# One hybrid mixer and mixture-of-experts layer: the way to the first expert, the last two experts and the first transposes rearranged

## The chip, the core and the metric

The kernel runs on one core of a Trainium2 chip. The time is the device time of one execution in microseconds (us). A profiled execution also has a span, from its first to its last instruction.

## The reference

256 tokens of width 1024 in float32 pass one layer. First a mixer: RMS norm, a projection to retention heads (4 of 128) and forgetting-attention heads (8 of 64), both kinds of attention, an output projection, added to the input. Then a mixture of experts, and a closing norm:

```python
h = h + mix @ w_out                                  # mixer
xs = rms_norm(h, norm_ffn_g)
logits = xs @ w_router + b_router                    # 32 experts
top_val, top_idx = lax.top_k(logits, 4); gates = softmax(top_val)
# for each expert e, on the tokens that picked it:
h1 = xb @ w1[e] + b1[e]                              # 1024 -> 2048
y = clamped_swiglu(h1) @ w2[e] + b2[e]               # 1024 -> 1024
out[token] += y * gate
return rms_norm(h + out, norm_final_g)
```

All 32 experts have tokens, so each expert's weights are read once: w1 is 8 MiB and w2 4 MiB, 384 MiB in all.

## The kernel before, in words

**Tiling.** Tokens stand in two tiles of 128, called tile 0 and tile 1 (`t`), the width in 8 blocks of 128 (`k`). PSUM has 8 banks. In the mixer each use of a bank is a named group of the list `GROUPS`, with the engine that reads it (`act` ScalarE, `dve` VectorE); TensorE counts `psum_full` up in the order of that list, the readers count `freed`.

**Start.** SyncE (SP) issues both tiles of x, four quarters of the first weight chunk (`fq`), constants and further chunks. TensorE transposes tile 0 and tile 1 (`uT00`, `uT01`, `uT10`, `uT11`, four blocks each); ScalarE copies the first group of each tile with the norm's gain as scale, VectorE the second; then come the projections.

**Router.** After the output projection (`out_chunk`, PE L735) VectorE adds each half of h (`add_mix`, L1355). Each tile then has: ScalarE's sum of squares, the root (a square root on ScalarE and one Newton step in small VectorE operations, L1176 to L1182), transposes of h, partial logits by groups of 32 columns (L778), their sum (L786), the best four of 32 (`pick`, L1380 to L1392). `stay_awake` (L805) issues 24 bfloat16 matmuls whose result nobody reads. Five small matmuls count each pick's position among its expert's tokens (L812 to L816); VectorE makes slot numbers of them and, per expert, a selection matrix `sel` (L1429).

**Split.** The normed h (`u`, with the gain in it, L1365) is split into three bfloat16 parts (`u_parts`). For tile 0 the last part is a GpSimd subtraction (L564), for tile 1 a VectorE one (L1541). A gather for an expert is 48 matmuls (3 parts, 2 tiles, 8 blocks, PE L826) of the parts with `sel`; ScalarE copies the result to `xT` (`read_xT`), one buffer.

**Experts.** 64 slots each. `first_layer` (L848) does 8 blocks of w1, with the gather for the next expert after block 5 and the addition of the last expert's result (`combine`, L835) in two parts; VectorE and ScalarE do the SwiGLU; `turn_act` and `turn_gates` transpose; `output_bias` and `second_layer` (L911) follow. The order on TensorE is first layer of expert i+1, then second layer of expert i.

**Weights.** A ring in SBUF holds two w1 and one w2. SP waits for a semaphore per piece (`w1_used` every two blocks, `h_ready` at a layer's end, `w2_used`, `y_done`) and issues the next load into the freed piece: w1 of 8 MiB in halves, for the third expert and the last two in quarters; w2 in halves, for the last expert in quarters, into the free half of the ring. The loads of the first two experts are issued during the mixer as its areas come free. After the last expert: `turn_act`, first `combine`, bias, second `combine`, `turn_gates`, then the last second layer, its two combines, and the closing norm in VectorE, ScalarE and GpSimd, with four stores.

## Time and profile before

| what | value |
|---|---|
| median of 3 runs | 1091.43 us (1089.14 to 1091.8) |
| the profiled execution | 1087.6 us |
| its span | 1085.8 us |
| TensorE matmul busy | 1018.0 us (94%) |
| VectorE busy | 282.9 us (26%) |
| ScalarE busy | 132.2 us (12%) |
| GpSimd busy | 17.6 us (2%) |
| bytes moved | 427.85 MB, mean 394 GB/s |
| mean granted TensorE clock | 0.992 |

The page divides the span into 40 slices of 27.1 us. A matmul's busy time includes pipelining, so the 94% alone doesn't say which engine sets the time; the chain of waits and the transfer rates do. In the rows PE is TensorE, PEld its weight loads, DVE VectorE, ACT ScalarE, POOL GpSimd, SP SyncE; a q behind a name is its instruction queue. An f32 matmul stands as two instructions. x24 means that 24 instructions are merged in one row, whose length is from the first start to the last end.

### The profile page before, as it was taken

What the parts mean: (1) busy time and instruction counts of PE and PEld (TensorE: products, weight loads), DVE (VectorE), ACT (ScalarE), POOL (GpSimd) and SP (SyncE); (2) the same over time, 40 slices, a digit from 0 to 9 for tenths busy, and PEclk for the clock granted to TensorE, in tenths of its full rate; (3) what the DMA queues carried; (4) which work ended last, traced back from release to release, by engine and by line L of the source; (5) the groups of instructions that cost most, each with busy time, mean ns of one, the idle gap of its engine ahead of it and who ended that gap; (6) DMA issues with size and microseconds to landing.
All of it is one profiled execution on the core that took longest, in us unless ns stands there. A gap on an engine that the chain in (4) does not pass through costs nothing.

```text
span 1085.8 us, 14240 instructions
## 1 busy us (share of the span) xinstructions
PE 1018.0 (94%) x5956; PEld 422.3 (39%) x5956; DVE 282.9 (26%) x561; ACT 132.2 (12%) x258; POOL 17.6 (2%) x28
## 2 busy tenths in 40 slices
PE   7999999999999999999999999999999999999995
PEld 6865554333333333333333333333333333333321
DVE  3374343122221222222222221122222222222223
ACT  1123132000000000000010000000000000000012
POOL 0120000000000000000000000000000000000000
PEclk9999999999999999999999999999999999999998
DMA  9942696999999999999999999999999999999993
GB/s 346 373 121 116 271 420 276 403 433 433 428 435 430 429 433 429 430 405 431 426 430 438 426 426 442 426 425 430 430 434 429 432 434 426 442 426 423 426 425 125
DMA packets 32472, 427.85 MB, mean 394 GB/s; under 512 B 5056, under 2 KB 5504, under 8 KB 14816
## 3 DMA queue, kind: packets, MB, share of 16 engines
q1 hardware_dynamic: 31520, 425.18, 92.6%
q0 software_dynamic: 768, 2.25, 0.8%
q8 instruction: 18, 0.29, 0.1%
q10 hardware_dynamic: 160, 0.07, 0.0%
q14 instruction: 6, 0.05, 0.0%
HBM read 426.42 MB, written 1.05 MB: 394 GB/s over the span
## 4 chain that ended last, share of the span: by engine, by line
PE 52%; DMA 45%; SPq 1%; issue 1%; DVE 1%; ACT 0%; DVEq 0%
DMA ring<-in_w_exp_in 28%; PE psum L848 17%; DMA ring<-in_w_exp_out 16%; PE psum L911 13%; PE psum L598 5%; PE psum L593 4%; PE psum L826 3%; PE psum L735 3%; PE psum L835 2%; PE psum L882 1%; PE psum L584 1%; PE psum L805 0%; DMA const<-in_table 0%; PE psum L864 0%; PE psum L890 0%
## 5 line engine op out<-in xcount | busy, mean ns | idle before, releaser
L848 PE MATMUL psum<-ring,state 128*64 128x512 f32 x2048 | 479.2, 600 | 33.8 <-DMA ring<-in_w_exp_in 32.1
L848 PEld LDWEIGHTS psum<-ring,state 128*64 128x64 f32 x2048 | 136.8, 136 | 301.4 <-issue 259.1
L911 PE MATMUL psum<-ring,state 128*64 128x512 f32 x1024 | 227.1, 593 | 13.4 <-DMA ring<-in_w_exp_out 13.3
L1452 DVE TENSOR_TENSOR acc<-acc,psum 128x1024 f32<-128x1024 f32 x64 | 78.1, 1221 | 485.2 <-PE psum L835 485.2
L985 ACT ACTIVATE state<-psum 128x512 f32<-128x512 f32 (+1 forms) x136 | 70.9, 545 | 834.0 <-PE psum L882 554.8
L911 PEld LDWEIGHTS psum<-ring,state 128*64 128x64 f32 x1024 | 72.3, 137 | 157.8 <-issue 132.3
L1457 DVE TENSOR_SCALAR state<-psum 128x512 f32<-128x512 f32 x32 | 22.2, 692 | 209.8 <-PE psum L848 209.8
L835 PE MATMUL psum<-state 64*128 64x512 f32 x256 | 72.0, 640 | 0.7 <-ACT state L985 0.7
L826 PEld LDWEIGHTS psum<-sel,state 128*128 128x128 bf16 x1536 | 53.7, 118 | 25.4 <-issue 25.4
L826 PE MATMUL psum<-sel,state 128*128 128x64 bf16 x1536 | 57.1, 198 | 0.0
L598 PE MATMUL psum<-ring 128*128 128x256 f32 x256 | 56.2, 380 | 0.7 <-ACT ring L985 0.7
L598 PEld LDWEIGHTS psum<-ring 128*128 128x128 f32 x256 | 48.3, 190 | 8.3 <-ACT ring L985 1.0
L593 PE MATMUL psum<-ring 128*128 128x512 f32 x96 | 41.5, 592 | 0.0
L835 PEld LDWEIGHTS psum<-state 64*128 64x128 f32 x256 | 19.3, 184 | 51.2 <-issue 49.4
L735 PE MATMUL psum<-ring,state 128*128 128x512 f32 x64 | 28.4, 594 | 0.0
L882 PEld LDWEIGHTS psum<-const,state 128*128 128x128 f32 x128 | 17.9, 210 | 26.0 <-issue 26.0
L593 PEld LDWEIGHTS psum<-ring 128*128 128x128 f32 x96 | 18.2, 190 | 22.2 <-issue 22.0
L882 PE MATMUL psum<-const,state 128*128 128x128 f32 x128 | 24.0, 310 | 0.0
L1459 DVE TENSOR_SCALAR state<-psum 128x512 f32<-128x512 f32 x32 | 22.1, 692 | 5.3 <-PE psum L848 5.3
L1465 DVE TENSOR_TENSOR state<-state 128x512 f32<-128x512 f32 x32 | 22.1, 692 | 2.3 <-ACT state L1101 1.2
L1461 DVE SCALAR_TENSOR_TENSOR state<-state 128x512 f32<-128x512 f32 x32 | 22.1, 692 | 1.1
L1101 ACT ACTIVATE state<-state 128x512 f32<-128x512 f32 x32 | 19.9, 623 | 1.1 <-DVE state L1457 1.1
(189 smaller groups left out, 340.7 us busy)
## 6 DMA issues: line engine op xcount, KB each, us to landing
ring<-in_w_exp_in SPq DMA_DIRECT2D x58, 4096.0 KB, 29.5
ring<-in_w_exp_out SPq DMA_DIRECT2D x62, 2048.0 KB, 19.9
ring<-in_w_exp_in SPq DMA_DIRECT2D x12, 2048.0 KB, 27.4
ring<-in_w_in SPq DMA_DIRECT2D x6, 2048.0 KB, 15.5
ring<-in_w_out SPq DMA_DIRECT2D x2, 2048.0 KB, 11.8
ring<-in_w_exp_out SPq DMA_DIRECT2D x4, 1024.0 KB, 28.7
ring<-in_w_in SPq DMA_DIRECT2D x4, 512.0 KB, 7.2
state<-in_table SPq DMA_DIRECT2D x1, 1028.0 KB, 15.0
```

Source lines behind the costliest of these rows:

```text
L593: ins = mm(bank(f"{name}{t}"), uT[:, k, t * P:(t + 1) * P], chunk_ap(name)[:, k, :], start=(k == 0), stop=(k == KC - 1))
L598: return mm(bank(f"{name}{m // 2}")[:, (m % 2) * SEQ:(m % 2 + 1) * SEQ], chunk_ap(name)[:, k, m * P:(m + 1) * P], uT[:, k, :], start=start ...
L735: ins = mm(bank(f"out{2 * t + n}"), mixT[:, t, OUT_ORDER[j], :], w2[:, j, n * NW:(n + 1) * NW], start=(j == 0), stop=(j == KC - 1))
L826: ins = mm(psum[:, XT, k * SLOTS:(k + 1) * SLOTS], u_parts[:, s, t, rows], sel[:, t, :], start=(n == 0), stop=(n == 5))
L835: ins = mm(psum[:, at + half, :], cab[rows, t, :], y[rows, :], start=True, stop=True)
L848: ins = mm(psum[half * 64:half * 64 + 64, H0 + n, :], xT[:, k, :], w1[slot][:, k, cols], start=(k == 0), stop=(k == KC - 1))
L882: ins = nc.tensor.transpose(psum[:, AT, j * P:(j + 1) * P], sg[:, j:NW:W2_ROWS], ident)
L911: ins = mm(psum[half * 64:half * 64 + 64, Y, :], lhs, weights[:, k, half * NW:(half + 1) * NW], start=False, stop=(k == KC - 1))
L985: return act_i(o, i, ACT.Copy, scale=scale)
L1452: v.tensor_tensor(acc[:, t, :], acc[:, t, :], psum[:, at:at + 2, :].rearrange("p b n -> p (b n)"), ALU.add).then_inc(comb_added, 1)
L1457: v.tensor_scalar(gm, psum[:, H0, :], LIMIT, None, ALU.min).then_inc(gm_ready, 1)
L1459: v.tensor_scalar(lc, psum[:, H1, :], LIMIT, -LIMIT, ALU.min, ALU.max).then_inc(lc_ready, 1)
```

## The change

Three parts, made together.

**Start.** VectorE first sets `sel` to zero; TensorE multiplies it with itself 36 times into a bank that is used later, before the first transposes. The transposes go group by group (`uT00`, `uT10`, `uT01`, `uT11`); ScalarE copies tile 0, VectorE tile 1. The first projection waits for the first two groups and, ahead of block 4, for the other two.

**Way to the first expert.** The output projection of tile 1 is done half by half of its columns, with transposes and logits of tile 0 and the first four transposes of tile 1 between. Tile 1's logits are direct f32 matmuls of the transposed h with the router (`second_logits`), with 10, 12 and 28 waking matmuls before, between and after; its sum of squares is made in two halves. `u` has no gain any more: the gain stands permuted in `g_perm` (a new small load) and is multiplied in by VectorE when it reads the gather into `xT`, which has two buffers now and is no longer ScalarE's to read. The parts of u are made in halves of 512 columns, the top part by taking the upper 16 bits; GpSimd has none of it, and loads only the final gain, earlier. One-hot and `picked` are made for both tiles at once. The gather runs part by part, and the first one waits for each part's half by itself. 13 waking matmuls stand before it. The gates are made after the first two reads of gathers are under way. For the third expert, the first two blocks of w1 are two loads, the first released by block 0 alone (`first_tile_used`).

**Last two experts.** w2 of expert 30 comes in quarters. The turns and the bias of expert 31 are issued ahead of block 6 of expert 30's second layer, into another bank (`XT`) and other buffers; the two combines of expert 30 stand ahead of blocks 2 and 4 of expert 31's second layer.

```diff
-    [("gT", "dve"), ("uT00", "act"), ("uT01", "dve"), ("uT10", "act"), ("uT11", "dve")]
+    [("gT", "dve"), ("uT00", "act"), ("uT10", "dve"), ("uT01", "act"), ("uT11", "dve")]
...
-    "xT": (5120, 512), "gm": (5632, 512), "lc": (6144, 512), "sg": (6656, 512),
+    "xT": (5120, 1024), "gm": (6144, 512), "lc": (6656, 512),
...
+            sp.dma_start(g_perm[:, :].rearrange("p (j b) -> p j b", j=W1_LOADS),
+                         norm_ffn_g[0].rearrange("(j p b) -> p j b", j=W1_LOADS, b=W1_ROWS)).then_inc(router_in, 16)
...
-                for q in range(4):
+                for n in range(2):
+                    if n == 0:
+                        sp.wait_ge(first_tile_used, r + 1)
+                    else:
+                        sp.wait_ge(w1_used, 3 * i0 + 1)
+                    sp.dma_start(w1[0][:, n, :], w_exp_in[0, 2, n:W1_ROWS * P:W1_ROWS, :]).then_inc(w1_third_in[n], 16)
+                for q in range(1, 4):
...
-                reload_w2(i0 + EXPERTS - 2, EXPERTS - 2)
+                sp.wait_ge(w2_used, i0 + EXPERTS - 2)
+                for q in range(2):
+                    load_w2_quarter(EXPERTS - 2, w2, q, w2_late_in)
+                sp.wait_ge(y_done, i0 + EXPERTS - 2)
+                for q in range(2, 4):
+                    load_w2_quarter(EXPERTS - 2, w2, q, w2_late_in)
...
-            pool.dma_start(gain, norm_ffn_g[0:1, :].to_broadcast([P, DM])).then_inc(gains_in, 16)
-            pool.wait_ge(parts_ready, 1)
-            nc.gpsimd.tensor_tensor(u_parts[:, 2, 0, :], u[:, 0, :], u_parts[:, 1, 0, :], ALU.subtract) \
-                .then_inc(split_done, 1)
-            pool.wait_ge(u_ready, TT)
             pool.dma_start(gain, norm_final_g.rearrange("(a d) -> a d", a=1).to_broadcast([P, DM])).then_inc(gains_in, 16)
...
+            pe.wait_ge(zeros_ready, 1)
+            for _ in range(FIRST_WAKING):
+                mm(bank("fq1")[:, 0:P], sel[:, :, :], sel[:, :, :], start=True, stop=True)
...
-            for t in range(TT):
-                pe.wait_ge(x_in[t], 16)
-                for g in range(2):
+            for g in range(2):
+                for t in range(TT):
+                    pe.wait_ge(x_in[t], 16)
                     transposes(f"uT{t}{g}", [acc[:, t, k * P:(k + 1) * P] for k in range(4 * g, 4 * g + 4)])
...
             for j in range(4, KC):
-                out_chunk(j, 1)
-                if j == KC - 3:
-                    turn_h(0)
-                if j == KC - 2:
-                    part_logits(0)
-            sum_logits(0)
-            turn_h(1)
-            part_logits(1)
-            sum_logits(1)
+                out_half(j, 1, 0)
+                if j == 5:
+                    turn_h("hT00", 0, "out0", 0, 4)
+                if j == 6:
+                    turn_h("hT01", 0, "out1", 4, 4)
+            for j in range(4, KC):
+                out_half(j, 1, 1)
+                if j == 4:
+                    free_bank(pe, "part0")
...
+                if j == 5:
+                    turn_h("hT10", 1, "out2", 0, 4)
...
+            for k in range(4):
+                second_logits(k)
+            stay_awake(10)
+            turn_h("hT11", 1, "out3", 4, 2)
+            turn_h("hT12", 1, "out3", 6, 2)
+            stay_awake(12)
+            for k in range(4, KC):
+                if k % 2 == 0:
+                    hT_read(f"hT1{k // 2 - 1}")
+                ins = second_logits(k)
+            ins.then_inc(psum_full, 1)
+
+            stay_awake(28)
+            pe.wait_ge(picked_ready, 1)
...
+                for s in range(3):
+                    for k in range(KC):
+                        if split and k % 4 == 0:
+                            pe.wait_ge((top_ready, mid_ready, low_ready)[s], (2, 3, 3)[s] + k // 4)
...
+                    if k == 0 and eager:
+                        ins.then_inc(first_tile_used, 1)
...
+                def turn_last():
+                    turn_act(i)
+                    output_bias(i, XT)
+                    turn_gates(i)
...
+                second_layer(i - 1, w2, w2_late_in, r + 1, between=((KC - 2, turn_last),))
+                second_layer(i, w2_last, w2_last_in, r + 1, last_actT, XT, ((2, combine_first), (4, combine_second)))
...
-            stay_awake()
-            pe.wait_ge(parts_ready, 3)
-            pe.wait_ge(split_done, TT)
+            stay_awake(13)
             rounds(pe, one_round)
...
+            add_mix(1, 1)
+            best_experts(0)
+            dve.wait_ge(psum_full, full("hT12"))
+            v.tensor_copy(hT[:, 6:8, P:SEQ], bank("hT12")[:, 0:2 * P].rearrange("p (j t) -> p j t", j=2)) \
+                .then_inc(freed["dve"], 1)
+            dve.wait_ge(sq_done, 3)
+            then(v.tensor_scalar(ss[:, TT + 1:TT + 2], ss[:, TT + 1:TT + 2], 1.0 / DM, RMS_EPS, ALU.mult, ALU.add))
...
+            refined_roots(H_ROOTS + 1)
+            dve.sem_inc(late_root_ready, 1)
+            best_experts(1)
...
+            late_rests(0)
...
+            def read_xT(g, buf):
+
+                dve.wait_ge(gath_done, g + 1)
+                v.tensor_tensor(xT[:, buf, :, :], psum[:, XT, :].rearrange("p (k s) -> p k s", k=KC),
+                                g_perm[:, :].rearrange("p (k a) -> p k a", a=1).to_broadcast([P, KC, SLOTS]), ALU.mult) \
+                    .then_inc(xT_ready, 1)
...
                 hidden_bias(0)
-                select_after(i0 + 1, 1)
+                read_xT(i0, 0)
+                select(1)
+                if isinstance(r, int):
+                    gates_by_expert()
+                read_xT(i0 + 1, 1)
+                select(2)
                 swiglu(i0)
```

## Rows read from the trace of the kernel before

**Rows 1.** Page, section 2: GB/s in 40 equal slices of the span.

```profile
GB/s 346 373 121 116 271 420 276 403 433 433 428 435 430 429 433 429 430 405 431 426 430 438 426 426 442 426 425 430 430 434 429 432 434 426 442 426 423 426 425 125
```

**Rows 2.** Chain of waits, 140 to 300 us: start us, length us, what.

```profile
289.10 24.47 DMA ring<-in_w_exp_out
```

**Rows 3.** Windows: each engine's busy us (count), then granted clock, DMA share, GB/s.

```profile
158.00:159.00 1.00, 0.66 (x8) 0.20 (x8) 0.90 (x4) 0.22 (x1) 0.00 (x0) 0.50 1.03 442
...
169.00:171.00 2.00, 2.00 (x12) 0.81 (x10) 0.00 (x0) 0.00 (x0) 0.00 (x0) 1.00 0.00 0
...
190.00:200.00 10.00, 10.00 (x92) 4.97 (x88) 0.00 (x0) 0.00 (x1) 0.00 (x0) 1.00 1.03 413
...
200.00:210.00 10.00, 10.00 (x50) 3.47 (x50) 3.93 (x10) 2.58 (x5) 0.00 (x0) 1.00 0.94 385
...
600.00:700.00 100.00, 92.58 (x546) 33.13 (x544) 21.28 (x38) 7.76 (x15) 0.00 (x0) 1.00 1.00 430
```

**Rows 4.** Timeline of SyncE's queue: start us, length us, queue, line, loads.

```profile
171.32 12.94 SPq L422 DMA_DIRECT2D ring<-in_w_exp_in  x4
...
191.85 10.56 SPq L416 DMA_DIRECT2D ring<-in_w_exp_in  x2
```

**Rows 5.** Timeline, start-up: start, length, engine, line, operation [idle before, releaser].

```profile
1.63 0.35 SPq L392 DMA_DIRECT2D acc<-in_x  x1
...
2.02 1.97 SPq L395 DMA_DIRECT2D ring<-in_w_in  x4
...
5.00 3.31 PE L584 MATMUL psum<-const,acc 128*128 128x128 f32 x16
...
7.08 2.40 DVE L1193 TENSOR_SCALAR ring<-psum,g_cols 128x128 f32<-128x128 f32 x8 [1.72 <-PE psum L584]
...
9.06 10.63 PE L598 MATMUL psum<-ring 128*128 128x256 f32 x48 [0.75 <-ACT ring L985]
```

**Rows 6.** Issues from 1.9 to 2.1 us: count, KB each, us to landing.

```profile
acc<-in_x SPq DMA_DIRECT2D x1, 512.0 KB, 4.2
...
ring<-in_w_in SPq DMA_DIRECT2D x1, 512.0 KB, 6.0
```

**Rows 7.** Timeline from 145 to 175 us.

```profile
149.51 1.04 PE L584 MATMUL psum<-const,acc 128*128 128x128 f32 x8
...
152.77 1.98 PE L735 MATMUL psum<-ring,state 128*128 128x512 f32 x4
...
158.32 0.16 DVE L1182 TENSOR_TENSOR inv_root<-inv_root,root_t 128x1 f32<-128x1 f32 x1
...
159.56 2.75 PE L805 MATMUL psum<-before_h,ident_h 128*128 128x128 bf16 x24
...
160.99 0.37 DVE L1390 TENSOR_REDUCE picked<-state 128x32 bf16<-128x128 f32 x1
...
163.08 0.42 DVE L1429 TENSOR_SCALAR sel<-const,slot_of 128x64 bf16<-128x64 f32 x2
...
163.68 1.23 DVE L1541 TENSOR_TENSOR state<-state 128x1024 bf16<-128x1024 f32 x1
...
165.00 1.74 PE L826 MATMUL psum<-sel,state 128*128 128x64 bf16 x48
...
167.64 7.09 PE L848 MATMUL psum<-ring,state 128*64 128x512 f32 x32 [0.89 <-ACT state L985]
```

**Rows 8.** Timeline of the end, TensorE and SyncE's queue.

```profile
1033.45 1.86 SPq L429 DMA_DIRECT2D ring<-in_w_exp_out  x4
...
1051.87 3.65 PE L911 MATMUL psum<-ring,state 128*64 128x512 f32 x16
...
1056.68 3.65 PE L911 MATMUL psum<-ring,state 128*64 128x512 f32 x16 [1.15 <-DMA ring<-in_w_exp_out]
...
1063.85 7.09 PE L911 MATMUL psum<-ring,state 128*64 128x512 f32 x32
```

**Rows 9.** Issue at 1034.9 us: KB, us to landing.

```profile
ring<-in_w_exp_out SPq DMA_DIRECT2D x1, 1024.0 KB, 31.7
```

More of the change, by code:

```diff
@@ L264, in build, with top_half @@
         u_parts = area("u_parts").bitcast(BF16).rearrange("p (s t d) -> p s t d", s=3, t=TT)
+        top_of_u = area("u").bitcast(BF16).rearrange("p (t d two) -> p t d two", t=TT, two=2)[:, :, :, 1]
+        part_area = area("u_parts").rearrange("p (s t n) -> p s t n", s=3, t=TT)
+        early_rest = [part_area[:, 1 + n, 1, :] for n in range(2)]
+        late_rest = [area("rest")[:, n * NW:(n + 1) * NW] for n in range(2)]
+        squares = part_area[:, 0, 1, :]
+        def top_half(words):
+            return words.bitcast(BF16).rearrange("p (n two) -> p n two", two=2)[:, :, 1]
         bias = area("bias")
@@ L312, in build @@
         w2_in = [sem(f"w2_in{j}") for j in range(W2_LOADS)]
+        w2_late_in = [sem(f"w2_late_in{q}") for q in range(4)]
         w2_last_in = [sem(f"w2_last_in{q}") for q in range(4)]
@@ new lines, in stay_awake, with second_logits @@
+            def stay_awake(n):
+                for _ in range(n):
+                    mm(bank("hT10")[:, 0:P], ident_h[:, :], before_h[:, :], start=True, stop=True)
+            def second_logits(k):
+                return mm(bank("logits1")[:, 0:EXPERTS], hT[:, k, P:SEQ], w_rt[:, k, :], start=(k == 0), stop=(k == KC - 1))
+            pe.wait_ge(freed["act"], drained("part0"))
+            free_bank(pe, "logits0")
+            mm(bank("logits0")[:, 0:EXPERTS], partial[:, :], stack, start=True, stop=True).then_inc(psum_full, 1)
@@ L829, in gather, with combine, first_layer @@
                 ins.then_inc(gath_done, 1)
-            def combine(t, at):
+            def combine(t, at, gate=cab):
                 for half in range(2):
                     rows = slice(half * SLOTS, (half + 1) * SLOTS)
-                    ins = mm(psum[:, at + half, :], cab[rows, t, :], y[rows, :], start=True, stop=True)
+                    ins = mm(psum[:, at + half, :], gate[rows, t, :], y[rows, :], start=True, stop=True)
                 ins.then_inc(comb_done, 1)
-            def first_layer(i, slot, landed, times, added=None, turned=None, following=True):
+            def first_layer(i, slot, landed, times, starts=None, added=None, turned=None, following=True, eager=False):
@@ L901, in output_bias, with second_layer @@
                 ins.then_inc(row_y_used, 1)
-            def second_layer(i, weights, landed, times):
+            def second_layer(i, weights, landed, times, hidden=actT, at=Y, between=()):
                 pe.wait_ge(actT_ready, i + 1)
                 for k in range(KC):
+                    for ahead_of, work in between:
+                        if k == ahead_of:
+                            work()
                     if k % (KC // len(landed)) == 0:
@@ L994, in square_roots, with scaled_uT @@
                 act_i(root_sqrt[:, cols], root_of[:, cols], ACT.Sqrt).then_inc(seed_ready, 1)
[L996 to L1000 removed]
+            def scaled_uT(g):
+                eng.wait_ge(psum_full, full(f"uT0{g}"))
+                for j in range(4):
+                    k = 4 * g + j
+                    ins = copy(uT[:, k, 0:P], bank(f"uT0{g}")[:, j * P:(j + 1) * P], scale=g_cols[:, k:k + 1])
                 ins.then_inc(freed["act"], 1)
@@ L1085, in _, with read_hT @@
-            eng.wait_ge(rest_ready, 2)
-            copy(u_parts[:, 1, 1, :], u[:, 1, :]).then_inc(parts_ready, 1)
+            def read_hT(name, first, n):
+                t = int(name[2])
+                eng.wait_ge(psum_full, full(name))
+                copy(hT[:, first:first + n, t * P:(t + 1) * P],
+                     bank(name)[:, 0:n * P].rearrange("p (j t) -> p j t", j=n)).then_inc(freed["act"], 1)
+            eng.wait_ge(freed["dve"], drained("out1"))
+            act_i(u[:, 0, :], acc[:, 0, :], ACT.Square, accum_out=ss[:, TT:TT + 1]).then_inc(sq_done, 1)
@@ new lines, in _ @@
+            square_roots(H_ROOTS)
+            read_hT("hT00", 0, 4)
+            read_hT("hT01", 4, 4)
+            eng.wait_ge(early_u_ready, 1)
+            copy(u_parts[:, 0, 0, :], top_of_u[:, 0, :]).then_inc(top_ready, 1)
+            read("part0", partial[:, :], bank("part0")[:, 0:P])
+            for n, cols in enumerate(HALVES):
+                eng.wait_ge(early_rest_ready, n + 1)
+                copy(u_parts[:, 1, 0, cols], top_half(early_rest[n])).then_inc(mid_ready, 1)
+            read_hT("hT10", 0, 4)
```

373 lines of the change are left out of this document (184 added, 189 removed), and 3 rows, old and new, of the table GROUPS.

## The prediction

> **What bounds the kernel now.** I read the page's transfer rates first, then the chain of waits, then windows. From the ninth slice on the weights stream at some 430 GB/s, with holes before it [rows 1]. In the chain everything up to 289.1 us is TensorE; from there on loads of expert weights end the waits [rows 2]. Between 600 and 700 us TensorE is busy 92.6 of 100 us while the stream is full at 430 GB/s [rows 3]: the stream is the bound. So the end is the last moment at which the stream stood empty, plus the bytes left at a fixed rate, plus what follows the last byte. The stream is empty at 169 to 171 us, runs at 413 GB/s from 190 to 200 and at 385 from 200 to 210 [rows 3], against 430 a loss of 0.4 and 1.0 us in those two. These holes are closed by TensorE: the third expert's load is issued at 171.32, when the first layer has used its first two of eight blocks, the fourth's at 191.85 [rows 4]. Hence three places count: whatever brings TensorE's first expert layer (167.64) forward moves the whole stream; what only starts the stream earlier within that stretch does not; and what follows the last byte counts in full.
>
> **Start-up.** TensorE takes 16 transposes in 3.31 us from 5.00, about 0.21 each, and the first projection begins at 9.06, waiting for ScalarE's copy of the last tile-1 group [rows 5]. Later eight such transposes take 1.04 us, 0.13 each [rows 7]. After the change the two groups that the first four k blocks need come first and go to two engines. Tokens of tile 1 land at 1.63 + 4.2 = 5.8 us [rows 5, 6]. Four transposes then take 0.5 (at the later pace) to 0.8 (at the early one), and VectorE needs half of its 2.40 us for eight copies, 1.2 [rows 5]: ready at 7.6 to 8.0. But the first quarter of the weights is issued at 2.02 and lands 6.0 later, at 8.0 [rows 5, 6]. So the projection starts at about 8.05: **1.0 us gained**, at either pace. Bounds: 0.6 (waking matmuls overrun the identity by some tenths, tile 1 late), 1.1. The 36 waking matmuls cost 36 x 0.115 = 4.1 us at most, by 24 in 2.75 [rows 7]; TensorE has nothing else from about 1 to 5 us. From there to 152 us TensorE is busy without a wait for a transfer, so the microsecond passes through.
>
> **From the output projection to the first expert layer**, on the clock of before. TensorE's last output matmul ends at 152.77 + 1.98 = 154.75 [rows 7]. The new order puts four transposes more ahead of it (about 0.4 us, beside a little less waiting): 155.05. The mixer sum of the last quarter is added by 155.85 (an add is some 0.7 us: half of the 1.23 of a 1024-wide one [rows 7] and latency). TensorE meanwhile does logits and 10 waking matmuls, then two pairs of transposes, at about 157.3. VectorE copies the second pair by 157.85, and only then starts the root: two small operations, ScalarE's square root, five small ones, 1.7 us in all: 159.55. Before, the root ended at 158.32 + 0.16 = 158.48 [rows 7]; this part loses 1.1. Picking takes 0.8; one-hot and reduction are now one pair over both tiles, 0.43 + 0.51. Picked at 161.4, where before it was 160.99 + 0.37 = 161.36 [rows 7]: **equal**. Bounds for the small f32 matmuls, whose 32 columns stand in no long row, are 0 and 0.13 each (a transposition's price): logits of four blocks are eight of them, so at most 1.0 us, which I take.
> Then it gains. Before, the position matmuls waited behind 24 waking ones until 159.56 + 2.75 = 162.3 [rows 7]; now TensorE is through its 28 waking ones at about 160.5 (28 at half of 0.115 us, 1.6, since the row of 24 lies in the stretch at 1.2 GHz [rows 3]) and waits for the picks: positions ready at 161.85. VectorE first does a half subtraction, which ends at 162.1, then slots and the first selection: 163.0, against 163.08 + 0.42 = 163.5 [rows 7]. Three half subtractions (0.7 each) follow, to 165.15; before, the last whole one ended at 163.68 + 1.23 = 164.9 [rows 7]. This is where the part without GpSimd is: its subtraction of tile 0 becomes two of VectorE's halves, which lie in its idle time before 155 us. The gather of 48 matmuls, 1.74 us, began after that [rows 7]. Now it goes by split part, 40 of 48 run while VectorE subtracts, and it ends at 165.45, not 166.74. VectorE's multiplied copy (0.7, after three small operations) ends at 166.4; TensorE starts at 166.5 against 167.64 [rows 7]: **1.1 us gained**. Ends: -0.3 (the root chain 0.7 later and each subtraction with latency) and 1.8 (wakes and gather never in the way).
> Costed at nothing: the 16-byte pieces of the permuted gain on SP's queue ahead of the output weights and the v and gate chunks (TensorE's projections from 9.06 on hide them; without that cover their issue time); the final gain's load, issued earlier on GpSimd's queue, and the dropped gain load (neither has a waiter near). VectorE takes 32 more copies of 0.7 us, one per expert, each before the layer that needs it, while TensorE runs a second layer of about 7 us [rows 8]; only if VectorE were late by more than that would 0.7 us per expert show. Behind VectorE's wait for each gather stand the next selection and the SwiGLU, due two blocks later. The exponentials' table and the gates now come after the first copy, under the first layer.
>
> **The third expert's eager load.** The first block alone is released, half of 3.68 us (167.64 to 171.32) or 1.8 us before [rows 4, 7]. Yet its last quarter still waits for the whole first layer, and the fourth expert's load (191.85) for TensorE's second. The stream then waits 1.8 us longer at those gates. I take **0**; bounds 0 and 1.8. The rule that speaks otherwise is in the Trainium skill, "DMA: Bandwidth & Descriptors", Rules for kernel authors: issue a load early and wait late, so that its fixed cost overlaps. By it the 1.8 us would come on top; by the row of 385 GB/s, which shows a gate still open at 200 us, they do not.
>
> **The last two experts.** TensorE does four blocks of the last but one's second layer by 1051.87 + 3.65 = 1055.5, waits for the second half until 1056.68, then does the rest, the turns, the two combinations and the bias with short waits, and begins the last second layer at 1063.85, which takes 7.09 [rows 8]. The last quarter of weights lands at about 1034.9 + 31.7 = 1066.6 (the fourth of four issues from 1033.45 on, spread over 1.86) [rows 8, 9]; from 1056.65 that is 2.5 per quarter. By quarters, blocks 4 and 5 have landed at 1054.2 and run to 1057.25. The turns and bias (about 1.2) fill the wait: 1058.45; blocks 6 and 7: 1060.2; the last layer with two combinations between its blocks (1.06 each): 1060.2 + 6.95 + 2.1 = 1069.25, and its last quarter, due at 1066.6, is needed at 1067.5. Before, 1070.94. **1.7 us gained**. If the quarters land later, the end is landing + 1.75: the gain falls to nothing only with the last quarter at 1069.2. Bounds: 1.0 and 2.5. The closing norm moves along unchanged.
>
> **Sum.** 1.0 + 1.1 + 0 + 1.7 = 3.8 us. The profiled execution took 1087.6 us (span 1085.8, 1.8 around it): 1083.8 after. The median of the runs is 1091.43, 3.8 above the profiled one, and the same difference gives **1087.6 us**. A measurement of this kernel can tell about 0.3% from no change, 3.3 us: the sum lies just beyond it.
>
> **Rivals.** *The eager load pays*: stream and TensorE shift together, 5.6 us, 1085.8. For it: the stream is empty at 171; against it: the gates above. Chance 0.12.
> *The new middle gives nothing*, since VectorE, with the root after its copy of the last transposes, becomes the bound of the picks and of the first layer: 2.7 us, 1088.7. For it: the 1.1 us lost at the root. Chance 0.15.
> *The clock falls*, the rival that ends slower. At 158 to 159 us the granted clock is 0.50, 1.2 GHz, after a stretch of transposes and narrow matmuls with waits between them [rows 3]. In the new order TensorE waits about 1 us for the picks and 0.5 for the selection. If the clock falls there, or before the 28 waking matmuls, these take 1.5 us more and delay the positions, and every microsecond of the first layer at 1.2 GHz costs half of one. It turns the sum negative once the first layer runs 4.7 us at the low level; with 6.6 us, a loss of 4.8 in all, 1092.4. Against it: TensorE idles 7.4 in 100 us at 600 to 700 with the clock at 1.00 [rows 3], that is one wait of over two us per expert, and waking matmuls now stand between the transposes. Chance 0.12, of which 0.05 ends slower.
> *It doesn't do what it says* (warming needless, quarters hidden by another wait): only the reorder of the start, 1.0, 1090.4. Chance 0.06.
> The forecast, 2.9 to 4.8 us of gain, has 0.55, four in five of it above 3.3. Faster by over 0.3%: 0.55 x 0.75 + 0.12 + a little = 0.55; within: 0.40; slower: 0.05. The range takes in the eager load with its noise and the fallen clock's cheaper half: 1084.2 to 1090.8.
>
> **What would show it.** Right: first projection at 8.0 to 8.2 us; first expert layer 2.1 us earlier (165.5); stream first refilled 4 us earlier, but the fourth expert's load only 2.1 earlier and less than 413 GB/s in the ten microseconds before it; the wait inside the last but one second layer gone; last second layer ending 3.8 earlier. Wrong: a granted clock under 1 after 159 us, picks later than 160.4, or a stream without holes at 190 to 205.

## The result, and the profile after

The changed kernel takes **1084.2 us** (median of four runs, 1083.58 to 1086.48); beside it the kernel before took 1090.91 (1089.14 to 1091.8). The ratio is 0.9949 with an interval of 0.9934 to 0.9963: faster, by some 5.6 us or half a percent (the medians alone say 6.7). The profiled execution took 1083.58 us with a span of 1081.8, so 4.0 us less of span than before.

Start-up, timeline of TensorE (start, length, engine, line, operation, count, idle before and releaser), answers to [rows 5]:

```profile
5.24 2.35 PE L609 MATMUL psum<-const,acc 128*128 128x128 f32 x16
8.05 10.60 PE L623 MATMUL psum<-ring 128*128 128x256 f32 x48 [0.46 <-DVE ring L1262]
```

The first projection starts at 8.05 where it was 9.06.

The way to the first expert, timeline of TensorE and VectorE, answers to [rows 7]:

```profile
158.03 0.16 DVE L1249 TENSOR_TENSOR inv_root<-inv_root,root_t 128x1 f32<-128x1 f32 x1
...
159.61 0.60 DVE L1465 TENSOR_REDUCE picked<-state 128x64 bf16<-128x256 f32 x1
...
160.27 0.19 PE L858 MATMUL psum<-picked,before_h 128*128 128x32 bf16 x1 [0.98 <-DVE picked L1465]
...
161.69 0.98 PE L873 MATMUL psum<-sel,state 128*128 128x64 bf16 x24 [0.39 <-DVE sel L1495]
...
162.95 0.99 PE L873 MATMUL psum<-sel,state 128*128 128x64 bf16 x24 [0.28 <-ACT state L1047]
...
163.98 0.69 DVE L1501 TENSOR_TENSOR state<-psum,g_perm 128x512 f32<-128x512 f32 x1 [0.22 <-PE psum L873]
...
164.93 7.09 PE L896 MATMUL psum<-ring,state 128*64 128x512 f32 x32 [0.99 <-DVE state L1501]
```

The first expert layer starts 2.71 us earlier (164.93, before 167.64); 1.01 of that came from the start, 1.70 from this stretch. The gather runs in two stretches while VectorE still makes parts.

SyncE's queue, answers to [rows 4], and the chain of waits, answers to [rows 2]:

```profile
166.89 2.04 SPq L500 DMA_DIRECT2D ring<-in_w_exp_in  x2
172.04 9.51 SPq L441 DMA_DIRECT2D ring<-in_w_exp_in  x3
189.14 10.54 SPq L435 DMA_DIRECT2D ring<-in_w_exp_in  x2
```

```profile
286.37 24.48 DMA ring<-in_w_exp_out
```

The first load is issued 4.4 us earlier (166.89, before 171.32), the fourth expert's only 2.71 (189.14, before 191.85), and in the chain TensorE hands over to the loads 2.73 us earlier. Windows (each engine's busy us, then granted clock, DMA share, GB/s), answers to [rows 3]:

```profile
169.00:171.00 2.00, 2.00 (x13) 0.73 (x10) 0.00 (x0) 0.00 (x0) 0.00 (x0) 1.00 1.01 422
190.00:200.00 10.00, 10.00 (x90) 4.77 (x88) 2.34 (x5) 1.50 (x3) 0.00 (x0) 1.00 1.04 419
200.00:210.00 10.00, 10.00 (x48) 3.30 (x46) 2.28 (x7) 0.60 (x1) 0.00 (x0) 1.00 0.98 395
...
600.00:700.00 100.00, 92.59 (x585) 33.81 (x582) 24.65 (x44) 6.30 (x12) 0.00 (x0) 1.00 1.00 430
```

In the ten microseconds ahead of the fourth expert's load, 179 to 189, the stream ran at 397 GB/s. The empty stretch at 169 to 171 is gone, 419 and 395 GB/s stand where 413 and 385 stood, and from 600 on nothing has changed. The tail, timeline of TensorE, answers to [rows 8]:

```profile
1048.85 5.32 PE L967 MATMUL psum<-ring,state 128*64 128x512 f32 x24
1054.10 0.75 PE L932 MATMUL psum<-const,sg 128*128 128x128 f32 x4
...
1055.48 3.65 PE L967 MATMUL psum<-ring,state 128*64 128x512 f32 x16
1059.07 1.13 PE L882 MATMUL psum<-state 64*128 64x512 f32 x4
...
1063.05 3.65 PE L967 MATMUL psum<-ring,state 128*64 128x512 f32 x16
```

From the first block of the last but one's second layer to the end of the last one it takes 1066.70 - 1048.85 = 17.85 us, without a wait; before, 1070.94 - 1051.87 = 19.07. So the tail gives 1.22, and 1.01 + 1.70 + 1.22 = 3.93 us is the 4.0 of the two spans. (The last but one's second layer starts 3.02 us earlier, 0.31 more than the first expert layer did; the last one ends 4.24 earlier, and 0.24 of that is gone again by the end of the span. The two nearly cancel.)

### The profile page after: what moved, and what is told of

Same layout as the page of the kernel before. It is cut to its first block, busy times and chain, and to the rows that moved or that the text cites. A ratio compares the mean times of both kernels' runs of the same rounds, so it can differ in the third digit from the quotient of the medians.

```text
span 1081.8 us, 14284 instructions
## 1 busy us (share of the span) xinstructions
PE 1020.7 (94%) x6005; PEld 424.6 (39%) x6005; DVE 300.4 (28%) x596; ACT 118.9 (11%) x233; POOL 15.2 (1%) x26
## 4 chain that ended last, share of the span: by engine, by line
PE 58%; DMA 39%; DVE 1%; issue 1%; SPq 1%; ACT 0%; DVEq 0%
DMA ring<-in_w_exp_in 25%; PE psum L896 21%; PE psum L967 14%; DMA ring<-in_w_exp_out 14%; PE psum L623 5%; PE psum L618 4%; PE psum L882 3%; PE psum L873 3%; PE psum L764 3%; PE psum L932 1%; PE psum L609 1%; PE psum L914 0%; PE psum L940 0%; PE psum L951 0%; PE psum L640 0%
## 5 line engine op out<-in xcount | busy, mean ns | idle before, releaser
L1047 ACT ACTIVATE state<-psum 128x512 f32<-128x512 f32 (+1 forms) x104 | 51.7, 528 | 798.2 <-PE psum L932 560.8
L1501 DVE TENSOR_TENSOR state<-psum,g_perm 128x512 f32<-128x512 f32 x32 | 22.1, 692 | 89.7 <-PE psum L873 89.7
L932 PEld LDWEIGHTS psum<-const,sg 128*128 128x128 f32 x128 | 17.9, 209 | 26.0 <-issue 26.0
L618 PEld LDWEIGHTS psum<-ring 128*128 128x128 f32 x96 | 18.2, 190 | 22.2 <-issue 22.0
L1167 ACT ACTIVATE sg<-state 128x512 f32<-128x512 f32 x32 | 20.2, 630 | 48.8 <-DVE state L1525 48.8
L932 PE MATMUL psum<-const,sg 128*128 128x128 f32 x128 | 24.0, 310 | 0.0
## 6 DMA issues: line engine op xcount, KB each, us to landing
ring<-in_w_out SPq DMA_DIRECT2D x2, 2048.0 KB, 11.4
```

The source lines that it names most:

```text
L618: ins = mm(bank(f"{name}{t}"), uT[:, k, t * P:(t + 1) * P], chunk_ap(name)[:, k, :], start=(k == 0), stop=(k == KC - 1))
L932: ins = nc.tensor.transpose(psum[:, AT, j * P:(j + 1) * P], sg[:, j:NW:W2_ROWS], ident)
L1047: return act_i(o, i, ACT.Copy, scale=scale)
L1501: v.tensor_tensor(xT[:, buf, :, :], psum[:, XT, :].rearrange("p (k s) -> p k s", k=KC), g_perm[:, :].rearrange("p (k a) -> p k a", a=1).to ...
```

## The experiments

Each kernel below was timed in several rounds beside the kernel before on the same chip. Where runs are compared in time, "by the medians" takes the difference of two medians, and "by the ratios" the difference of two ratios to the kernel before, times 1090 us; each ratio has an interval of some 1.5 us to either side. Where a cause is looked for, the traces are used. The three groups ran on three chips. The four of the first group ran beside a kernel before of 1089.64 us, the second group beside 1090.29, the third beside 1089.59.

To compare the streams of two kernels I summed the transfer rates over windows of 2 us and noted when 380, 370, ... MB were left to move; the difference to the kernel before is called the **lead** of the stream. With the marks shifted by 1 MB single entries change by up to 0.7 us, so differences of a few tenths say nothing. "About at" is the time in the changed kernel, "one waking" the second run with one waking matmul. In us:

| MB left | about at | changed | fourth in quarters | that, no eager load | that, expert 13 ahead | old order, waking | one waking |
|---|---|---|---|---|---|---|---|
| first layer's start | | 2.7 | 2.1 | 1.7 | 1.3 | 2.3 | 1.1 |
| 380 | 174 us | 4.3 | 3.7 | 1.8 | 3.0 | 4.2 | 2.6 |
| 370 | 199 us | 2.7 | 3.7 | 2.6 | 2.7 | 2.6 | 1.5 |
| 250 | 478 us | 2.9 | 4.0 | 3.1 | 3.4 | 2.6 | 0.8 |
| 240 | 503 us | 2.8 | 3.2 | 3.4 | 4.8 | 1.5 | -0.8 |
| 100 | 828 us | 2.9 | 3.3 | 3.6 | 4.8 | 1.6 | -0.7 |

### First group: parts taken away, and one gate

**The changed kernel again**, no edit.

> The changed kernel itself, on the same chip as the next three, as their base. In its first trace the first expert layer starts at 164.93 us, the stream's last hole is near 203, the last second layer ends at 1066.7. Sum of the parts by the traces: 4.0 us under the kernel before. If the 5.6 us of the medians are real, the ratio comes out near 0.995 again; if they were noise of the stream, near 0.9963.

1083.74 us, ratio 0.9948 (0.9934 to 0.9963), span 1081.5. The yardstick of this group.

**Without the eager load.**

```diff
-                    if n == 0:
-                        sp.wait_ge(first_tile_used, r + 1)
-                    else:
-                        sp.wait_ge(w1_used, 3 * i0 + 1)
+                    sp.wait_ge(w1_used, 3 * i0 + 1)
```

> Only the eager load is undone: both loads of the third expert's first two blocks wait for block 1. Theory (gates): 0 us against the changed kernel; the stream is refilled 1.8 us later, but the fourth expert's load is issued at the same 189 us and the rate of 180 to 190 us rises from 374 to some 420 GB/s. Rival (the eager load pays): 1.8 us slower.

1084.42 us, ratio 0.9949 (0.9936 to 0.9963), against 0.9948: no difference that the intervals show. SyncE's queue:

```profile
170.23 0.80 SPq L497 DMA_DIRECT2D ring<-in_w_exp_in  x2
...
190.76 10.56 SPq L435 DMA_DIRECT2D ring<-in_w_exp_in  x2
```

This execution started its first layer late, at 166.55. It did not wait for x: although its 36 waking matmuls had run, its transposes took 3.67 us (2.35 in the changed kernel) and its first projections 11.04 (10.60):

```profile
5.77 3.67 PE L606 MATMUL psum<-const,acc 128*128 128x128 f32 x16
9.24 11.04 PE L620 MATMUL psum<-ring 128*128 128x256 f32 x48
```

Reckoned from the first layer the load goes out 3.7 us later, against 2.0 in the changed kernel (166.89 - 164.93), and the next gate 24.2 us later, as there. The gates swallow the eager 1.7 us. The leads say the same: without the eager load 1.1 us at the first layer's start and 1.3 at 250 and at 100 MB left, in the changed kernel run again 2.3, then 2.5 and 2.3. The times alone would not settle it, as the medians differ by 0.7.

**The fourth expert's w1 in quarters**, each released by its own two blocks.

```diff
-                reload_w1(i0 + 3, 3, 1)
+                for q in range(4):
+                    if q < 3:
+                        sp.wait_ge(w1_used, 3 * (i0 + 1) + q + 1)
+                    else:
+                        sp.wait_ge(h_ready[1], i0 + 2)
+                    load_w1_quarter(3, 1, q, ...)
...
```

> The changed kernel with one addition: the fourth expert's first weights come in quarters, each released by two used blocks of the second expert's first layer, where two halves waited for four. Theory (gates): the holes at 187 to 190 and 200 to 210 us close (they hold about 300 of 430 GB/s over 3 us and 395 over 10 us, 0.9 + 0.8, and the eager load's 1.8 is in them), so the end comes 2 to 3 us earlier. Rival (the stream does not lose there, or loses it again later): 0.

1082.36 us, ratio 0.9928 (0.9914 to 0.9942), 1.4 us under the changed kernel of its group by the medians, 2.2 by the ratios; the intervals just overlap. Windows:

```profile
190.00:200.00 10.00, 10.00 (x92) 4.81 (x90) 1.74 (x5) 1.04 (x3) 0.00 (x0) 1.00 1.02 433
200.00:210.00 10.00, 10.00 (x50) 3.41 (x48) 2.87 (x7) 1.06 (x2) 0.00 (x0) 1.00 1.00 424
```

The holes that [rows 3] shows there are closed, and the lead between 380 and 370 MB is kept (3.7, 3.7) where the changed kernel lost 1.6 of its 4.3. So these gates are what held the stream. But part of it went again at about 484 us, where I had expected nothing (0.8 in the table, 0.5 as an average over the marks on either side).

**The tail of before**: halves, and the turns, bias and combinations between the two second layers again.

```diff
...
-                second_layer(i - 1, w2, w2_late_in, r + 1, between=((KC - 2, turn_last),))
-                second_layer(i, w2_last, ..., last_actT, XT, ((2, combine_first), (4, combine_second)))
+                second_layer(i - 1, w2, w2_late_in[0:2], r + 1)
+                turn_act(i)
+                combine_first()
+                output_bias(i, XT)
+                combine_second()
+                turn_gates(i)
+                second_layer(i, w2_last, w2_last_in, r + 1, last_actT, XT)
```

> The changed kernel with the end of before: the last but one w2 in halves, the turns after that layer, both combines and the bias ahead of the last second layer. By the traces the new end is worth 1.2 us (from the start of the last but one second layer to the end of the last: 17.85 against 19.07). Theory: 1.2 us slower than the changed kernel. Rival (the prediction's 1.7): 1.7. Rival (hidden by the stream's last quarter): 0.

1085.58 us, ratio 0.9967 (0.9954 to 0.998): 1.8 us slower than the changed kernel by the medians, 2.1 by the ratios, and the wait is back.

```profile
1049.48 3.65 PE L968 MATMUL psum<-ring,state 128*64 128x512 f32 x16
1054.36 3.65 PE L968 MATMUL psum<-ring,state 128*64 128x512 f32 x16 [1.22 <-DMA ring<-in_w_exp_out]
...
1061.53 7.09 PE L968 MATMUL psum<-ring,state 128*64 128x512 f32 x32
```

1049.48 to 1068.62 is 19.14 us against 17.85: 1.3 in the trace, a wait of 1.22 and almost nothing else.

### Second group: the warming matmuls and a second hole

**The start of before**: no waking matmuls, transposes tile by tile.

```diff
-            for _ in range(FIRST_WAKING):
-                mm(bank("fq1")[:, 0:P], sel[:, :, :], sel[:, :, :], start=True, stop=True)
...
-            for g in range(2):
-                for t in range(TT):
+            for t in range(TT):
+                for g in range(2):
```

> The changed kernel with the start of before: tile by tile, ScalarE the first group of each tile, no waking matmuls. Theory: first projection at 9.0 instead of 8.05 us, all else equal, 1.0 us slower than the changed kernel. Rival (absorbed later): 0.

1085.33 us, ratio 0.9959 (0.9946 to 0.9971), some 1.2 us more than the changed kernel by the ratios. In its trace the second tile of x was late, and the first projections were slow too:

```profile
7.57 1.97 PE L609 MATMUL psum<-const,acc 128*128 128x128 f32 x8 [0.59 <-DMA acc<-in_x]
9.92 11.37 PE L623 MATMUL psum<-ring 128*128 128x256 f32 x48 [0.38 <-ACT ring L1042]
```

**One waking matmul in place of 36**, the new order kept.

```diff
-            for _ in range(FIRST_WAKING):
+            for _ in range(1):
```

> Of the 36 first waking matmuls one is left. Theory (prediction): the transposes take 0.21 instead of 0.13 us each, but the first projection still starts within 0.3 us of 8.05, since its weights land at 8.0. Rival (the waking matmuls carry the gain): the projection starts 0.5 to 1 us later, or runs its first matmuls at half pace for some microseconds (24 matmuls of 0.22 would show as 0.44).

1086.01 us, ratio 0.9963 (0.995 to 0.9975): some 1.6 us slower by the ratios, where I had given these matmuls no part in the gain. Its trace mixes two things, a tile of x that TensorE waited for until 7.66, and slow first projections; so it was run again, below.

**No waking matmuls on the way to the first expert** (the 10, 12, 28 and 13 removed).

```diff
...
-            stay_awake(28)
...
-            stay_awake(13)
```

> The 10, 12, 28 and 13 waking matmuls before the first expert layer are left out. The stretch from 154 to 160 us then holds transposes and narrow matmuls with waits, as before the change, where the granted clock fell to 0.50 at 158 and rose at 164.6. Theory (the clock rival of the prediction, with its condition made true): the granted clock falls to 0.5 between 157 and 165 us and the first expert layer, now at 164.9, runs partly at 1.2 GHz: 1 to 3 us slower. Rival (waking matmuls needless): clock 1.00 throughout, 0 or up to 0.3 faster.

1085.68 us, ratio 0.9954 (0.9938 to 0.997). The medians say 1.5 to 1.9 us slower, the ratios 0.6, and the intervals overlap; the trace is plain. Its windows and timeline:

```profile
159.00:160.00 1.00, 0.00 (x0) 0.00 (x0) 0.93 (x3) 1.00 (x2) 0.00 (x0) 1.00 1.00 426
160.00:161.00 1.00, 0.29 (x5) 0.19 (x5) 0.96 (x4) 0.81 (x3) 0.00 (x0) 0.74 0.92 393
161.00:162.00 1.00, 0.40 (x8) 0.41 (x9) 0.96 (x4) 0.45 (x1) 0.00 (x0) 0.50 0.39 164
...
170.00:171.00 1.00, 1.00 (x4) 0.27 (x2) 0.00 (x0) 0.00 (x0) 0.00 (x0) 0.64 0.90 229
```

```profile
160.19 0.19 PE L855 MATMUL psum<-picked,before_h 128*128 128x32 bf16 x1 [2.63 <-DVE picked L1461]
...
165.33 9.74 PE L893 MATMUL psum<-ring,state 128*64 128x512 f32 x32 [0.98 <-DVE state L1497]
```

TensorE waits 2.63 us for the picks, the granted clock falls to 0.50 (1.2 GHz) right after, and the first layer takes 9.74 us instead of 7.09: some 5.4 us of it, to about 170.7, at 1.2 GHz, for 2.65 us. That is half a microsecond for each one at the low level, as the prediction reckoned. The layer begins 156.83 us after the first projection (8.50), in the changed kernel 156.88 (8.05 to 164.93): the waking matmuls have no part in the 1.70 us by which the layer comes earlier, that is the new order; what they save is the layer's own pace. This is the rival "the clock falls", and the waking matmuls are what keeps it away: with them the clock is 1.00 all along, while in the kernel before it stood at 0.50 already [rows 3].

**Both holes**: the fourth expert in quarters, and expert 12's w1 in quarters, its third ahead of expert 10's w2.

```diff
...
+                sp.wait_ge(w1_used, 3 * (i0 + x) - 3)
+                load_w1_quarter(x, 0, 2, twelfth)
                 reload_w2(i0 + CAUGHT_UP + 1, CAUGHT_UP + 1)
                 sp.wait_ge(h_ready[1], i0 + x - 1)
-                load_w1(x, 0, 1)
+                load_w1_quarter(x, 0, 3, twelfth)
...
```

> The kernel with the fourth expert's w1 in quarters, and the thirteenth's (expert 12) too, its third quarter issued ahead of the w2 load for expert 10, where nothing was issued from 461 to 484 us. In all kernels so far the stream falls to 188 to 262 GB/s in 2 to 4 us near 484 (1.8 us lost, 2.6 in the kernel with the fourth in quarters). Theory: this hole closes and the end comes 1.8 to 2.6 us earlier than with the fourth in quarters alone, 3 to 4 under the changed kernel. Rival (TensorE sets the pace there, so the hole only moves): 0.

1082.62 us, ratio 0.9939 (0.9926 to 0.9951): no better than quarters for the fourth expert alone. My theory of that hole fell. SyncE's queue, and what it waited for between 455 and 490 us (line, releaser: us in total, times, longest):

```profile
438.45 5.41 SPq L441 DMA_DIRECT2D ring<-in_w_exp_in  x3
454.69 5.23 SPq L454 DMA_DIRECT2D ring<-in_w_exp_out  x2
459.96 0.43 SPq L441 DMA_DIRECT2D ring<-in_w_exp_in  x1
482.89 3.78 SPq L454 DMA_DIRECT2D ring<-in_w_exp_out  x2
```

```profile
SPq L454 <- PE psum L976: 40.5, 4, 22.2
```

The third quarter went out with the first two, long before the hole; what starves the stream is the 22.2 us wait after it, for a w2 piece that TensorE frees only with its second layer of expert 10. Behind that wait in the queue stands expert 13's w1, whose place is free already.

### Third group: the wait itself, and the start once more

**Expert 13's first half ahead of expert 11's w2**, with the fourth expert in quarters.

```diff
...
                 load_w1(x, 0, 1)
+                sp.wait_ge(w1_used, 3 * (i0 + x + 1) - 4)
+                load_w1(x + 1, 1, 0)
+                reload_w2(i0 + x - 1, x - 1)
+                sp.wait_ge(h_ready[1], i0 + x)
+                load_w1(x + 1, 1, 1)
...
```

> The changed kernel with the fourth expert's w1 in quarters, and in addition the first half of expert 13's w1 loaded ahead of expert 11's w2, where SyncE until now issues nothing for 22 us (460 to 483 us) although the first half of that ring slot has been free since about 469 us. Theory (the hole at 482 to 486 us is the order of the loads: SyncE waits for TensorE's second layer of expert 10 at 483 while another load could go): an issue at about 469 us, 2-us windows from 480 to 490 all above 400 GB/s, the stream afterwards 1.0 to 1.8 us earlier than in the kernel with quarters alone, 1080.5 to 1081.4 us against 1082.4. Rival (the ring is simply empty there, or the stream's loss is only moved to the next hole): the hole closes but another opens within the next 30 us, 1082.4 as with quarters alone.

**1080.75 us**, ratio 0.9919 (0.9906 to 0.9932), the fastest kernel of the study, 3 to 3.5 us under the changed one, with intervals apart. Against quarters alone it is 1.6 us by the medians and 1.0 by the ratios, where the intervals overlap; there the trace decides. SyncE's queue, and windows:

```profile
460.73 8.03 SPq L435 DMA_DIRECT2D ring<-in_w_exp_in  x2
483.52 3.76 SPq L454 DMA_DIRECT2D ring<-in_w_exp_out  x2
```

```profile
482.00:484.00 2.00, 2.00 (x12) 0.72 (x10) 0.85 (x5) 0.00 (x0) 0.00 (x0) 1.00 0.95 410
484.00:486.00 2.00, 2.00 (x12) 0.69 (x10) 0.00 (x0) 0.00 (x0) 0.00 (x0) 1.00 0.95 410
486.00:488.00 2.00, 2.00 (x12) 0.60 (x10) 0.00 (x0) 0.60 (x1) 0.00 (x0) 1.00 1.07 459
```

The second issue of the first row ends at 468.8 us, in the gap in which nothing was issued before, and the stream stays at 410 GB/s and more where it had fallen. Its first layer began 0.8 us later than with quarters alone, yet its lead rises from 3.4 to 4.8 where the other falls from 4.0 to 3.2. No new hole opened.

**Quarters for the fourth expert, no eager load.**

> The changed kernel with the fourth expert's w1 in quarters but the third expert's first load waiting for two blocks again. With the fourth expert's gate out of the way, does the earlier release count? Theory (a release ahead of TensorE's next gates is worth only what those gates leave; the quarters still wait for TensorE's blocks of the second expert, from about 187 us on, and 8 MiB loaded from 167 on at 430 GB/s last until 186): most is still lost, 0 to 1.0 us slower than with both, 1082.4 to 1083.4. Rival (the load release pays in full once the fourth load comes in quarters): 1.8 us slower, 1084.2.

1082.3 us, ratio 0.994 (0.9926 to 0.9954): the median as with both, the ratio 1.3 us above, with intervals that overlap. Its lead less its own first layer's is 1.4 at 250 MB (3.1 - 1.7), with the eager load 1.9 (4.0 - 2.1): 0.5 us in favour of the eager load. At 100 MB, behind the place at 484, it is the other way about, 1.9 (3.6 - 1.7) against 1.2 (3.3 - 2.1). So even with the next gate open no run shows the full 1.8; how much between 0 and 1.3 us the early issue pays there is open.

**Waking matmuls, old order of transposes and copies.**

> The changed kernel with its 36 waking matmuls at the start, but with the first transposes and their copies in the order of before. It tells what of the start's gain is the order. By the order alone (first projection waits for ScalarE's copy of the last tile-1 group again): first projection 0.6 to 1.0 us later than in the changed kernel of this call, time 0.6 to 1.0 us longer than 1084, 1084.6 to 1085.2. If the waking alone brings the gain: 1084 and a first projection within 0.2 us. What varies between runs is the landing of the second x tile (5.8 to 6.6 us in the kernels with waking matmuls so far), so the trace is read by the time between that tile's landing and the first projection.

1084.63 us, ratio 0.9958 (0.9942 to 0.9974).

```profile
5.39 1.98 PE L609 MATMUL psum<-const,acc 128*128 128x128 f32 x16
8.38 10.63 PE L623 MATMUL psum<-ring 128*128 128x256 f32 x48 [1.01 <-ACT ring L1045]
```

The changed kernel, run again, had its second x tile at the same time, 6.2 us, began its transposes at 5.38 and its projection here:

```profile
8.46 10.60 PE L623 MATMUL psum<-ring 128*128 128x256 f32 x48 [0.46 <-DVE ring L1262]
```

In these two traces the order gives nothing once TensorE is awake. The times do not settle it: the old order costs 0.4 to 0.9 us by the medians and 1.0 by the ratios, with intervals that overlap. Nor do they agree on what waking gives under the old order: beside the start of before (1085.33 us, 0.9959) this kernel is 0.7 us faster by the medians and 0.1 by the ratios.

**One waking matmul, again.**

> The changed kernel with 1 in place of 36 waking matmuls at the start, once more on another chip, since in both kernels without them the second x tile was used only at 7.6 us, against 5.8 to 6.6 with them. If that tile's late landing was chance: it lands at 5.8 to 6.6 here, the first projection starts by 8.8, and the time is within 1.0 us of 1084 plus what slower first transposes cost (12 of them 0.5 to 0.9 us longer). If missing waking matmuls do cost 2 us: 1085.5 to 1086.5 again, and the first 48 projection instructions span 11.4 to 11.8 us rather than 10.6.

1085.92 us, ratio 0.9967 (0.9955 to 0.9979): 2 us slower a second time, now with x in time.

```profile
5.16 3.67 PE L609 MATMUL psum<-const,acc 128*128 128x128 f32 x16
8.63 11.67 PE L623 MATMUL psum<-ring 128*128 128x256 f32 x48
```

The late landing was chance: here the tile was there at 5.8. What stays is the pace: the transposes take 3.67 us and the first projections 11.67, against 10.60 in the changed kernel. Its lead then falls from 0.8 to -0.8 at 484 us.

## Why the prediction was right, and where it was wrong

**The range: met by luck.** The measured 1084.2 us lies on the very end of the range, 1084.2 to 1090.8. That end was put there for a rival, the eager load that pays (1085.8, with noise), and the traces refute this rival. The direction, the list of places that count and the terms in the profiled pair (3.8 forecast, 4.0 measured) were right; the step to the median was not.

**What bounds the kernel: right, and incomplete.** The stream's lead at every later point is that of TensorE's first layer (2.7, and 2.7 to 2.9), as the argument from gates said. But I took the last hole to be the one at 200 to 210 us. There is one more, in the kernel before too; [rows 1] has it as the eighteenth slice, 405 GB/s, which I passed over:

```profile
484.00:486.00 2.00, 2.00 (x12) 0.68 (x10) 1.97 (x8) 0.08 (x1) 0.00 (x0) 1.00 0.84 360
486.00:488.00 2.00, 2.00 (x12) 0.61 (x10) 0.19 (x2) 0.00 (x0) 0.00 (x0) 1.00 0.73 205
488.00:490.00 2.00, 2.00 (x12) 0.72 (x10) 0.00 (x0) 0.03 (x1) 0.00 (x0) 1.00 0.77 262
```

It cost the forecast nothing, since the changed kernel has it at nearly the same size, but it held the next gain. How much of a lead it takes differs between executions (0.1, 0.8, 1.1 and 1.6 us in the table, and one kernel gained 0.3); why is open.

**Start: the term right, its reason wrong.** 1.0 us was forecast, 1.01 measured in the profiled pair. But I wrote "at either pace" and gave it to the order of the groups. The step that failed is the one that gave TensorE's pace, and with it the waking matmuls, no weight. Cut down to one under the new order, they are missed by 1.6 and 2.1 us by the ratios in two runs, and in the three traces with one or none of them the first 48 projection instructions took 11.4 to 12.0 us rather than 10.6; the order gave nothing between the two traces with the same landing of x. Three things stand against a simple rule. The times leave up to 1.0 us for the order. The kernel before has no waking matmuls, and its one trace shows slow transposes but projections of 10.63 us [rows 5]. And the kernel without the eager load has all 36 and still ran its transposes in 3.67 us. So the waking matmuls make the quick pace likely, not certain; what decides it no run here shows. The start is also less sharp than one trace says: the first projection of the kernels with all 36 began anywhere from 8.05 to 9.44, mostly with the landing of x.

**Way to the first expert: right in mechanism, under-sized.** 1.1 us forecast, 1.70 measured, within the bounds. By the kernel without the middle waking matmuls it is the new order that gives them; its parts (half columns, gather part by part, the copy on VectorE, no GpSimd) were not tried one by one. On the clock of before (1.0 added) the root ended at 159.2 rather than 159.55, the picks at 161.2 rather than 161.4, the last subtraction at 164.45 rather than 165.15, the gather at 164.95 rather than 165.45. Two terms were taken too long: a third of a microsecond around the root, and the half subtractions, which took 0.65 each back to back (1.29 for two) where I took 0.7 with a gap. The three small operations that I put between gather and copy ran before the gather's end.

**Eager load: 0, right.** Issued 4.4 us earlier, the stream led by 4.3 at 380 MB left and by 2.7 at 370. The rule of the Trainium skill, "DMA: Bandwidth & Descriptors", Rules for kernel authors, that the fixed cost of a transfer issued early overlaps, stood beside the other possible outcome, a gain of 1.8 us. The traces here show none of it: with the early issue and without, the stream's lead at 250 MB is within 0.2 us of that of the first layer, and the ratios are 0.9948 and 0.9949. The limit here was the next load's release.

**Tail: right in mechanism, over-sized.** 1.7 forecast, 1.22 measured. The reorder removes no work, so it could give only the waits that stood in the stretch, and [rows 8] shows 1.15 us of them. My sum of pieces came to 17.4 us where 19.07 - 1.15 = 17.9 was the least possible: turns and bias take 1.38 (1054.10 to 1055.48), not 1.2, and the ten blocks after them take 9.1 (1055.48 to 1066.70 less two combinations of 1.06), where I took 8.7; the six before them were 0.1 quicker. By the medians the old tail costs 1.8; what the 0.5 beyond the trace is, is open.

**From the profiled pair to the medians: wrong.** The forecast of 1087.6 missed 1084.2 by 3.4 us, and two things went into that. First, it started from a median of three executions, 1091.43; the later series of 11 to 13 executions of the same kernel have medians of 1089.59 to 1090.29, so the start was 1.1 to 1.8 too high. Second, I carried over the profiled execution's distance to that median (3.8 us) unchanged, so that the gain of the medians would equal the 3.8 of the terms; it was 5.6. The changed kernel's own profiled execution lies only 0.6 under its median. The profiled execution of before (1087.6) was an uncommonly quick one: of the 40 other executions of that kernel on record only two were quicker. Its first projections ran at full pace [rows 5], while the three other traces with one or no waking matmul took 0.8 to 1.4 us more between first projection and first layer than the changed kernel. That would account for about one of the missing 1.8, and it is inferred, since no other execution of the kernel before has a trace. The rest is open. One thing on record bears on it: of the 36 executions of the kernel before in the three groups, 19 had a mean granted clock of 0.992 to 0.994 and a median of 1090.2 us, 17 one of 0.995 to 0.997 and 1088.6, while all nine of the changed kernel lay at 0.995 or 0.996. The profiled one, with 0.992, was quick for its kind. Whether the clock's fall at 158 us [rows 3] is what the others lack, no trace shows.

**The rivals.** The eager load does not pay: shown in the traces, as long as the fourth expert's gate stands. The new middle gives nothing: refuted by 1.70 us. The clock falls: it does not here, but it does at once without the waking matmuls, for 2.65 us of first layer. That the change doesn't do what it says: refuted by the 1.70 us of the middle and the 1.22 of the tail.

## What to carry to other kernels

Where weights stream through a ring, list the queue's waits in order and ask of each what stands behind it with its place already free. Two such places (the fourth expert's half, expert 13's behind expert 11's w2) gave together more than the tail's whole rearrangement, and issuing one load earlier gave nothing as long as the next gate stood. Bound a reordering by the waits in its stretch before adding up pieces. And when the profiled execution lies well below the median, don't carry that distance over: look for what in it was lucky.

## What the hardware showed that was not expected

**A pace that the granted clock doesn't show.** With one waking matmul, between 9 and 11 us, the row says a granted clock of 1.00 and TensorE busy throughout, yet 4 instructions of the projection run per microsecond; from 11 us on it is 6 to 7, as in the changed kernel from 9 us on:

```profile
9.00:10.00 1.00, 1.00 (x4) 0.76 (x3) 1.00 (x5) 1.00 (x3) 0.00 (x0) 1.00 1.03 381
10.00:11.00 1.00, 1.00 (x4) 0.82 (x3) 1.00 (x2) 0.20 (x2) 0.00 (x0) 1.00 1.06 403
11.00:12.00 1.00, 1.00 (x6) 0.87 (x6) 0.64 (x5) 0.20 (x1) 0.00 (x0) 1.00 1.14 311
```

The 36 waking matmuls do not always prevent it: without the eager load, with all 36, it was 5 per microsecond from 9 to 11 us.

**The first transfers land unevenly.** The second tile of x, the same 512 KB issued at the same time, was there at 6.0 us in the changed kernel's trace, and TensorE waited for it until 7.44 in that of a kernel with the same start (expert 13 ahead). That is 1.4 us on the first projection (8.05 and 9.44) that no edit caused, and it passes through to the first expert layer (164.93 and 166.31).
